# Queues ordered by planned operand times, and an RG-LRU stage with its small work on other engines

## Chip, cores and metric

One Trainium2 chip; the program runs on 8 cores, each with one sequence of the batch. The time is that of the slowest core, in microseconds of device time, from launch to end. Several runs of the kernel before are shown, and one profiled execution, whose trace is that of the slowest core (core 5).

## What is computed

A decoder trunk of two layers over x of 8 sequences x 2048 positions x 1024 channels, in float32 outside the matrix products:

```python
for l in range(2):
    if l == 1: k1, k2, v = shared_kv(h)                  # RMSNorm, product, rotation
    h = h + 0.5 * swiglu_ffn(rmsnorm(h))                 # 1024 -> 2 x 2816 -> 1024
    u = rmsnorm(h)
    h = h + (rglru_block(u) if l == 0 else diff_attn_layer(u, k1, k2, v))
    h = h + 0.5 * swiglu_ffn(rmsnorm(h))
return rmsnorm(h)

def rglru_block(u):
    gate, xb = split(u @ w_in + b_in)                    # 1024 -> 2 x 1024
    xb = causal_conv4(xb)                                # four taps in each channel
    gx, ga = sigmoid(block_diagonal(xb) + gate_b)        # 4 blocks of 256
    a = sigmoid(lam) ** (8 * ga)
    b = sqrt(1 - a * a) * (gx * xb)
    hs = scan(hs_t = a_t * hs_(t-1) + b_t)               # over the 2048 positions
    return (hs * gelu(gate)) @ w_out + b_out
```

The attention has 8 heads with two softmax maps each, (softmax(q1 k1) - lam softmax(q2 k2)) v, causal, a norm per head and an output projection.

## The kernel before

Channels lie on partitions, positions on the free axis; the residual stream stays in on-chip memory as 8 chunks of 128 channels x 2048 positions. Positions go in 4 blocks of 512. Matrix operands are bf16, and weights are cast by the DMAs that GpSimd issues (L386 is the DMA helper, for GpSimd's and SP's alike). Every operation goes through a helper, so that a line names a kind of operation: L348 matmul, L352 transpose, L359 ScalarE activation, L365 and L367 tensor_scalar, L371 scalar_tensor_tensor, L374 tensor_tensor, L381 copy, L666 scan.

`Prog.add` records each operation with the tiles that it reads and writes and finds what it depends on; `Prog.emit` puts a wait on it for each dependence that earlier waits don't cover. Each engine has one queue, served strictly in order, and the order of a queue is simply that in which the Python code calls the helpers. So the overlap is written out by hand: in the feed-forward stages (22 chunks of 128 hidden units in 5 groups) the products are followed by their evictions, and the norm of the next stage is dealt out between them (`NormTail`, and the "deferred" list).

The RG-LRU stage (`emit_rg`) goes in 8 steps s_, each a block of 512 positions and half the channels (4 chunks c). A step has two loops over c. In the first, `gb` of the step before (gate-branch product, gelu, GpSimd product with the scan's result) and `gates` of this one (two products, two tanh on ScalarE, u on VectorE), with a square for the norm on ScalarE and its product with a matrix of ones. In the second, `decay` (three exp, one ln, a GpSimd product), `x_proj` and `conv` of the next step's channel, one chunk of the output projection (`out_mo`), the `scan` of the channel before, and the `cast` of the convolution to bf16 on ScalarE. `x_proj` copies three values of history into the buffer and out of it again, on GpSimd, around the ScalarE identity that fills it; there is one such buffer:

```python
CP("pool", XB[:, 0:3], dv("hist", 3 * ch, 3))
ACT(XB[:, 3:3 + NB], px, AF.Identity, bias=cv("rg_b_in", 8 + ch))
CP("pool", dv("hist", 3 * ch, 3), XB[:, NB:NB + 3])
```

The attention (`emit_attn`) goes over 320 steps (head pair, head, query block, key tile): the two score products of the next step, some matmuls of a "filler" (the projections of the next head pair, at the end the output projection), the score-by-value products of this step, and at the end of a query block an epilogue on VectorE and ScalarE, dealt out over the next four steps. In the last head pair SP reloads the residual (four DMAs, `reload`) and then the output weights (`wo_chunk`, eight DMAs, each scaled to bf16 on VectorE, L365).

Of the kernel before, what the change touches and what calls it, by code (L numbers as in the profile page):

```python
# [22 lines left out]
GRAN = 64  # L23
LAMBDA_INIT = 0.8 - 0.6 * math.exp(-0.3 * 1)
# [35 lines left out]
class Op:  # L60
    __slots__ = ("eng", "fn", "deps", "inc", "semval", "dma_sem", "dma_val", "seq")
# [53 lines left out]
class Prog:  # L115
# [7 lines left out]
    def add(self, eng, fn, reads=(), writes=(), dma=None, n_dma=1):  # L123
# [5 lines left out]
        op.dma_sem = dma  # L129
        op.dma_val = None  # L130
        self.seq += 1
        op.seq = self.seq
        deps = {}

        def add_dep(o):
            if o is None:
                return
            if o.dma_sem is not None:
                key = ("dma", id(o))
            else:  # L140
                if o.eng == eng and eng == "pe":
                    return
                key = o.eng
            cur = deps.get(key)
            if cur is None or o.seq > cur.seq:
                deps[key] = o

        for r in reads:
            for (ar, lo, hi) in r.rngs:
                for g in range(lo // GRAN, (hi - 1) // GRAN + 1):  # L150
                    add_dep(ar.last_w[g])
        for w in writes:
            for (ar, lo, hi) in w.rngs:
                for g in range(lo // GRAN, (hi - 1) // GRAN + 1):
                    add_dep(ar.last_w[g])
                    rd = ar.readers[g]
                    if rd:
                        for o in rd.values():
                            add_dep(o)
        rkey = eng if dma is None else ("dma", id(op))  # L160
        for r in reads:
            for (ar, lo, hi) in r.rngs:
                for g in range(lo // GRAN, (hi - 1) // GRAN + 1):
                    rd = ar.readers[g]
                    if rd is None:
                        rd = ar.readers[g] = {}
                    rd[rkey] = op
# [5 lines left out]
        op.deps = list(deps.values())  # L173
        if dma is not None:
            c = self.dma_count.get(dma, 0) + n_dma
            self.dma_count[dma] = c
            op.dma_val = 16 * c
        self.ops[eng].append(op)
        return op

    def emit(self, nc):
        for e in self.ENGS:
# [85 lines left out]
def build_program(stages=ALL_STAGES):  # L268
# [22 lines left out]
    with ExitStack() as es:  # L291
# [8 lines left out]
        R2_BYTES = 76 * 1024 + 64  # L300
# [46 lines left out]
        def MM(out, lhsT, rhs, start, stop, shared=False):  # L347
            P.add("pe", lambda e: e.matmul(out.ap, lhsT.ap, rhs.ap, start=start, stop=stop, skip_group_check=shared),  # L348
                  reads=[lhsT, rhs], writes=[out])

        def TR(out, in_, ident):
            P.add("pe", lambda e: e.transpose(out.ap, in_.ap, ident.ap), reads=[in_, ident], writes=[out])  # L352
# [4 lines left out]
        def ACT(out, in_, func, bias=0.0, scale=1.0):  # L357
            rd = [in_] + [x for x in (bias, scale) if isinstance(x, Ref)]
            P.add("act", lambda e: e.activation(out.ap, in_.ap, func, bias=_a(bias), scale=_a(scale)),  # L359
                  reads=rd, writes=[out])  # L360

        def TS(eng, out, in0, s1, s2, op0, op1=None):
            rd = [in0] + [x for x in (s1, s2) if isinstance(x, Ref)]
            if op1 is None:
                P.add(eng, lambda e: e.tensor_scalar(out.ap, in0.ap, _a(s1), None, op0), reads=rd, writes=[out])  # L365
            else:
                P.add(eng, lambda e: e.tensor_scalar(out.ap, in0.ap, _a(s1), _a(s2), op0, op1), reads=rd, writes=[out])  # L367

        def STT(eng, out, in0, s, in1, op0, op1):
            rd = [in0, in1] + ([s] if isinstance(s, Ref) else [])  # L370
            P.add(eng, lambda e: e.scalar_tensor_tensor(out.ap, in0.ap, _a(s), in1.ap, op0, op1), reads=rd, writes=[out])  # L371

        def TT(eng, out, in0, in1, op):
            P.add(eng, lambda e: e.tensor_tensor(out.ap, in0.ap, in1.ap, op), reads=[in0, in1], writes=[out])  # L374
# [5 lines left out]
        def CP(eng, out, in_):  # L380
            P.add(eng, lambda e: e.tensor_copy(out.ap, in_.ap), reads=[in_], writes=[out])  # L381

        def DMA(eng, out, in_, sem, reads=(), writes=()):
            oa = out.ap if isinstance(out, Ref) else out
            ia = in_.ap if isinstance(in_, Ref) else in_
            return P.add(eng, lambda e: e.dma_start(out=oa, in_=ia), reads=reads, writes=writes, dma=sem)  # L386
# [12 lines left out]

        def norm_sq(tb, cs):  # L400
            ts = slice(tb * NB, (tb + 1) * NB)
            for c in cs:
                sq = SQ[cnt["sq"] % S.nsq][:, :]
                cnt["sq"] += 1
                ACT(sq, S.HT[:, c, ts], AF.Square)
# [813 lines left out]
```

How the kernel before makes its waits and increments, by code:

```python
            def run(e, engobj):  # L229
                for op in self.ops[e]:
                    todo = waits[id(op)]
                    if op.fn is None:
                        for key, v in todo:
                            engobj.wait_ge(sems[key], v)
                        continue
                    for key, v in todo[1:]:
                        engobj.wait_ge(sems[key], v)
                    ins = op.fn(engobj)
                    if todo:
                        first = ins[0] if isinstance(ins, list) else ins
                        first.wait_op(sems[todo[0][0]], todo[0][1], "sem-ge")
                    if op.dma_sem is not None:
                        for one in (ins if isinstance(ins, list) else [ins]):
                            one.then_inc(sems[op.dma_sem], 16)
                    elif op.inc:
                        ins.then_inc(sems[e], 1)
```

## Time and profile before

| | |
|---|---|
| Runs | 3026.78, 3029.95, 3317.63 us, median 3029.95 |
| Profiled execution | 3027.82 us |
| Span of its trace (slowest core) | 3026.3 us; the eight cores 3017.2 to 3026.3 |
| Mean granted TensorE clock, all cores | 0.948 to 0.955 |
| Busy in the span | TensorE 2695.7, VectorE 1363.5, ScalarE 950.4, GpSimd 373.1 us |

The span runs from the first to the last instruction. The stages follow one another with some overlap: first norm to 44 us, feed-forward to 494, RG-LRU to 907, two feed-forward stages with a turn at 1369 to 1423 us, attention with its projections from 1853 to 2497, the last feed-forward from 2544 on. A stage in which TensorE is busy all the time is bound by it; in the others one looks at what each engine waited for. A line of a table by stretch reads: start and end, length, then the busy time (and instructions) of TensorE, its weight loads, VectorE, ScalarE and GpSimd, then TensorE's granted clock as a share of 2.4 GHz, the DMA engines' share and GB/s. In the rows PE is TensorE, DVE VectorE, ACT ScalarE, POOL GpSimd; R is on-chip memory, EC its small constants, ps PSUM.

### The profile page before, as it was taken

The numbers are of one execution on the slowest core, as the hardware profiler recorded it, in microseconds if no ns is written. First come the engines' busy times: TensorE is split into PE (matmuls) and PEld (weight loads), VectorE is DVE, ScalarE is ACT, GpSimd is POOL, SyncE is SP. The second block draws the span as 40 slices with busy tenths as digits, with TensorE's granted clock in tenths as the row PEclk, the third lists the DMA queues.
The fourth block names the chain that finished last, engine by engine and source line by source line (L and its number), as shares of the span: only waits on it lengthen the run. The fifth ranks groups of instructions, "written<-read, shape, count | busy, mean of one in ns | idle before, by whom it ended". The sixth has DMA issues, their size and how long they took to land.

```text
span 3026.3 us, 33570 instructions; the slowest of 8 cores (3017.2 to 3026.3 us)
## 1 busy us (share of the span) xinstructions
PE 2695.7 (89%) x13792; PEld 1212.9 (40%) x13792; DVE 1363.5 (45%) x2294; ACT 950.4 (31%) x1790; POOL 373.1 (12%) x612
## 2 busy tenths in 40 slices
PE   5999999566569999998999999788889599999997
PEld 2444443122224444443444444345545344444442
DVE  3323445554443433338423444764554444333346
ACT  3011113656562001113011113266667464011113
POOL 1110000222231000000110000111212120110000
PEclk8999999778889999999999999889999799999998
DMA  8545322000014433312542223410101421443202
GB/s 161 53 51 71 40 29 33 9 0 1 0 14 52 43 39 42 42 17 30 53 49 28 29 35 98 108 38 19 33 22 43 139 21 26 52 49 42 31 12 111
DMA packets 230858, 133.59 MB, mean 44 GB/s; under 512 B 187824, under 2 KB 197296, under 8 KB 230576
## 3 DMA queue, kind: packets, MB, share of 16 engines
q0 software_dynamic: 200192, 82.85, 24.0%
q1 hardware_dynamic: 30512, 48.59, 5.0%
q8 instruction: 108, 1.77, 0.2%
q14 instruction: 46, 0.38, 0.0%
HBM read 189.08 MB, written 16.78 MB: 68 GB/s over the span
## 4 chain that ended last, share of the span: by engine, by line
PE 75%; DVE 12%; ACT 7%; DMA 2%; issue 2%; POOL 2%; SPq 1%; DVEq 0%; POOLq 0%; ACTq 0%
PE ps L348 74%; DVE R L371 6%; ACT R L359 5%; DVE R L374 3%; POOL R L374 1%; DVE R L365 1%; DMA R<-xT 1%; DVE R L666 1%; ACT L359 1%; DMA R<-diff_w_o 1%; DVE EC L983 1%; DVE R L367 0%; ACT ps L359 0%; DVE R L965 0%; SPq L386 0%
## 5 line engine op out<-in xcount | busy, mean ns | idle before, releaser
L348 PE MATMUL ps<-R 128*128 128x512 bf16 (+3 forms) x13440 | 2612.3, 355 | 175.1 <-ACT R L359 103.5
L348 PEld LDWEIGHTS ps<-R 128*128 128x128 bf16 (+1 forms) x13440 | 1186.9, 99 | 1581.4 <-DVE R L371 202.3
L359 ACT ACTIVATE R<-ps 128x512 bf16<-128x512 f32 (+2 forms) x1020 | 530.5, 556 | 1605.2 <-PE ps L348 1587.5
L374 DVE TENSOR_TENSOR R<-R,ps 128x512 bf16<-128x512 f32 x352 | 241.9, 688 | 928.2 <-PE ps L348 927.2
L371 DVE SCALAR_TENSOR_TENSOR R<-ps,R 128x512 f32<-128x512 f32 x672 | 464.6, 692 | 295.3 <-PE ps L348 195.9
L371 DVE SCALAR_TENSOR_TENSOR R<-R,EC 128x512 bf16<-128x512 f32 (+2 forms) x480 | 285.3, 647 | 38.9 <-ACT R L359 33.3
L386 POOL DMA_DIRECT2D R<-ffn_w_in x88 | 109.5, 1261 | 1437.6 <-PE ps L348 1436.8
L359 ACT ACTIVATE R<-R 128x512 bf16<-128x512 f32 (+1 forms) x348 | 201.5, 621 | 166.9 <-PE ps L348 107.7
L348 PE MATMUL ps<-R,EC 128*128 128x512 bf16 x224 | 85.6, 438 | 138.3 <-ACT R L359 128.8
L374 DVE TENSOR_TENSOR R<-ps,R 128x512 f32<-128x512 f32 x160 | 103.7, 686 | 141.7 <-PE ps L348 141.7
L374 POOL TENSOR_TENSOR R<-R,EC 128x128 bf16<-128x128 bf16 x256 | 104.9, 426 | 427.1 <-ACT R L359 423.1
L359 ACT ACTIVATE R<-ps,EC 128x512 f32<-128x512 f32 x96 | 65.8, 688 | 130.0 <-POOL R L381 69.4
L348 PEld LDWEIGHTS ps<-R,EC 128*128 128x128 bf16 x224 | 22.0, 98 | 207.2 <-ACT R L359 197.6
L374 POOL TENSOR_TENSOR R<-R 128x512 f32<-128x512 f32 (+1 forms) x64 | 81.6, 1274 | 153.4 <-ACT R L359 153.3
L365 DVE TENSOR_SCALAR R<-R,EC 128x128 bf16<-128x128 f32 (+2 forms) x264 | 66.3, 321 | 46.7 <-DMA R<-diff_w_o 23.5
L965 DVE COPY R<-ps 128x387 f32<-128x387 f32 x64 | 35.8, 559 | 85.8 <-PE ps L348 84.9
L374 DVE TENSOR_TENSOR R<-R 128x512 bf16<-128x512 f32 (+1 forms) x96 | 65.4, 711 | 9.4 <-DMA R<-R 8.5
L386 POOL DMA_DIRECT2D R<-ffn_w_out x88 | 49.7, 680 | 50.4 <-PE ps L348 50.4
L359 ACT ACTIVATE R<-R,EC 128x512 f32<-128x512 f32 x64 | 51.8, 809 | 1.2
L359 ACT ACT_TABLE_LOAD x35 | 44.9, 1283 | 1.7 <-PEq L269 1.1
L367 DVE TENSOR_SCALAR R<-R,EC 128x512 f32<-128x512 f32 x32 | 17.5, 547 | 59.3 <-ACT R L359 59.2
L666 DVE TENSOR_TENSOR_SCAN R<-R,EC 128x512 f32<-128x512 f32 x32 | 41.0, 1280 | 5.6 <-POOL EC L381 4.6
(30 smaller groups left out, 208.8 us busy)
## 6 DMA issues: line engine op xcount, KB each, us to landing
R<-ffn_w_in POOLq DMA_DIRECT2D x88, 512.0 KB, 7.9
R<-ffn_w_out POOLq DMA_DIRECT2D x88, 256.0 KB, 11.2
R<-xT SPq DMA_DIRECT2D x4, 2048.0 KB, 26.9
h_spill<-R SPq DMA_DIRECT2D x4, 2048.0 KB, 7.6
R<-R SPq DMA_DIRECT2D x256, 32.0 KB, 1.9
R<-h_spill SPq DMA_DIRECT2D x4, 2048.0 KB, 14.6
outT<-R SPq DMA_DIRECT2D x4, 2048.0 KB, 7.0
R<-rg_w_in POOLq DMA_DIRECT2D x2, 2048.0 KB, 28.2
```

Of the source, the lines that this page charges most:

```text
L348: P.add("pe", lambda e: e.matmul(out.ap, lhsT.ap, rhs.ap, start=start, stop=stop, skip_group_check=shared), reads=[lhsT, rhs], writes=[out])
L359: P.add("act", lambda e: e.activation(out.ap, in_.ap, func, bias=_a(bias), scale=_a(scale)), reads=rd, writes=[out])
L365: P.add(eng, lambda e: e.tensor_scalar(out.ap, in0.ap, _a(s1), None, op0), reads=rd, writes=[out])
L367: P.add(eng, lambda e: e.tensor_scalar(out.ap, in0.ap, _a(s1), _a(s2), op0, op1), reads=rd, writes=[out])
L371: P.add(eng, lambda e: e.scalar_tensor_tensor(out.ap, in0.ap, _a(s), in1.ap, op0, op1), reads=rd, writes=[out])
L374: P.add(eng, lambda e: e.tensor_tensor(out.ap, in0.ap, in1.ap, op), reads=[in0, in1], writes=[out])
L386: return P.add(eng, lambda e: e.dma_start(out=oa, in_=ia), reads=reads, writes=writes, dma=sem)
L666: P.add("dve", lambda e: e.tensor_tensor_scan(u.ap, a_.ap, u.ap, h0.ap, ALU.mult, ALU.add), reads=[a_, u, h0], writes=[u])
L965: P.add("dve", lambda e, src=src, dst=dst: e.tensor_copy(dst.ap.rearrange("p a b -> p (a b)"), src.ap), reads=[src], writes=[dst])
L983: P.add("dve", lambda e: e.tensor_reduce(s4.ap, SQF[:, :, :].ap, mybir.AxisListType.X, ALU.add), reads=[SQF[:, :, :]], writes=[s4])
```

## The change

Two things. First, `emit` now begins with `schedule`, which gives each engine's queue a new order before waits are set. Each operation carries an estimated cost (time on its engine) and lat (time until others see its result), set in the helpers. The planner walks through time: for every engine it looks at the next not yet placed operations of its queue (LOOK of them, and no more than REACH behind the oldest one left in the whole program), takes the one that can start first by the planned ends of what it depends on, with program order deciding between those that can start within SLACK of the engine's next free moment, and of the engines' choices places the earliest. SP's operations, GpSimd's DMAs, operations with a function table on ScalarE, and TensorE's writes to one PSUM bank keep program order among themselves. Two score products of a step stay next to each other ("glue").

Second, in the RG-LRU stage: the history and state copies go from GpSimd to VectorE; there are two convolution buffers (paid for with the second rstd buffer); three of four casts and the norm's squares go to GpSimd; the four gate-branch products of the step before come ahead of the gates; decay is split in two, with one term placed in the fourth channel's convolution buffer; and evictions are called one channel later.

```diff
+LOOK = {"pe": 96, "act": 24, "dve": 24, "pool": 16, "sp": 1}
+REACH = 600
+SLACK = 0.12
...
+    def schedule(self):
+        everything = sorted((op for e in self.ENGS for op in self.ops[e]), key=lambda o: o.seq)
...
+            if op.eng == "sp":
+                keys.append("sp")
+            elif op.dma_sem is not None:
+                keys.append("pooldma")
+            if op.table is not None:
+                keys.append("table")
+            for (ar, lo, hi) in op.banks:
+                keys.append(("bank", lo // 2048))
...
+        def find(e):
...
+                st = max(t, nxt[e])
+                key = (max(st, nxt[e] + SLACK), op.seq)
+                if top is None or key < top[0]:
+                    top = (key, st, op)
+                if st <= nxt[e] + SLACK:
+                    break
+            return top
...
+            for e in self.ENGS if follow is None else ():
+                top = find(e)
+                if top is not None and (pick is None or (top[1], top[2].seq) < (pick[1], pick[2].seq)):
+                    pick = top
+            key, st, op = pick
...
+            if op.table is not None and op.table != table:
+                table = op.table
+                cost += 1.4
+            nxt[e] = st + cost
+            end = st + cost + op.lat
+            if op.dma_sem is not None:
+                fifo = max(fifo, st + cost) + op.lat - 2.0
+                end = fifo + 2.0
...
     def emit(self, nc):
+        self.schedule()
...
+                  reads=[lhsT, rhs], writes=[out], cost=max(0.057, width(rhs) * 0.00042), lat=0.18)
...
+                  reads=rd, writes=[out], cost=0.08 + 0.00083 * width(in_) + 0.1 * (len(rd) - 1), table=TABLE.get(func))
+
+        def ew(eng, r):
+            return 0.07 + width(r) * (0.00222 if eng == "pool" else 0.00104)
...
+                         cost=1.2 if eng == "pool" else 0.1, lat=2.0 + size / 170.0)
...
+        def norm_sq1(tb, c, eng="act"):
...
+            if eng == "act":
+                ACT(sq, h, AF.Square)
+            else:
+                TT(eng, sq, h, h, ALU.mult)
...
-        rg_xb = BS(8192, F32, (NB + 4,))
+        rg_xb = [BS(6144, F32, (NB + 4,)), BS(8256, F32, (NB + 4,))]
...
+            S.nrstd = 1
...
-                CP("pool", XB[:, 0:3], dv("hist", 3 * ch, 3))
-                ACT(XB[:, 3:3 + NB], px, AF.Identity, bias=cv("rg_b_in", 8 + ch))
-                CP("pool", dv("hist", 3 * ch, 3), XB[:, NB:NB + 3])
+                ACT(rg_xb[c % 2][:, 3:3 + NB], px, AF.Identity, bias=cv("rg_b_in", 8 + ch))
...
+                CP("dve", XB[:, 0:3], dv("hist", 3 * ch, 3))
                 TS("dve", xc, XB[:, 0:NB], cv("rg_conv_w", ch), cv("rg_conv_b", ch), ALU.mult, ALU.add)
+                CP("dve", dv("hist", 3 * ch, 3), XB[:, NB:NB + 3])
...
+            def cast(s_, c, eng="pool"):
...
+            def m_of(c):
+                return (rg_m[0], rg_m[1], rg_xc[3], rg_m[0])[c][:, :]
...
-                CP("pool", h0, rg_u[c][:, NB - 1:NB])
+                CP("dve", h0, rg_u[c][:, NB - 1:NB])
...
-                for c in range(4):
-                    if s_ > 0:
-                        gb(s_ - 1, c)
+                for kind, c in (("b",0),("b",1),("c",3),("b",2),("b",3),("g",0),("g",1),("g",2),("g",3)):
...
-                        norm_sq((s_ - 3) // 2, [4 * ((s_ - 3) % 2) + c])
+                        ones.append(norm_sq1((s_ - 3) // 2, 4 * ((s_ - 3) % 2) + c, "pool"))
...
-                    decay(s_, c)
                     if s_ + 1 < NS:
                         x_proj(s_ + 1, c)
+                    decay1(s_, c)
...
+                    if c > 0:
+                        decay2(s_, c - 1)
```

## Rows read from the trace of the kernel before

**Rows 1.** The page: busy shares; TensorE's busy tenths in 40 slices.

```profile
PE 2695.7 (89%) x13792; PEld 1212.9 (40%) x13792; DVE 1363.5 (45%) x2294; ACT 950.4 (31%) x1790; POOL 373.1 (12%) x612
...
PE   5999999566569999998999999788889599999997
```

**Rows 2.** Table by stretch: three stages, two turns, one RG step, the tail.

```profile
44.00:494.00 450.00, 450.00 (x2058) 195.15 (x2058) 167.03 (x244) 61.03 (x102) 34.08 (x38) 1.00 0.41 47
494.00:541.00 47.00, 28.86 (x120) 10.19 (x118) 37.42 (x60) 21.31 (x38) 3.18 (x9) 0.91 0.30 45
541.00:907.00 366.00, 225.34 (x833) 85.43 (x834) 174.41 (x227) 225.12 (x338) 101.13 (x154) 0.82 0.03 3
687.00:735.00 48.00, 28.51 (x116) 11.47 (x116) 21.74 (x29) 28.45 (x44) 12.32 (x21) 0.86 0.00 1
...
1369.00:1423.00 54.00, 42.62 (x170) 15.67 (x168) 45.23 (x70) 23.51 (x40) 2.69 (x5) 0.91 0.15 25
...
1880.00:2497.00 617.00, 518.48 (x4141) 293.12 (x4140) 340.96 (x826) 361.11 (x844) 117.50 (x274) 0.91 0.22 55
...
2976.00:3026.30 50.30, 27.71 (x97) 8.90 (x95) 32.87 (x50) 21.07 (x37) 0.00 (x0) 0.75 0.45 167
```

**Rows 3.** Who waited for whom in the RG stage: total us, times, longest.

```profile
PE ps L348 <- ACT R L359: 125.8, 44, 11.0
POOL EC L381 <- DVE R L666: 94.1, 29, 4.0
...
ACT R L359 <- POOL R L381: 58.0, 27, 3.5
```

**Rows 4.** VectorE by kind in four RG steps (640 to 832 us): busy, mean ns | idle before.

```profile
L371 DVE SCALAR_TENSOR_TENSOR R<-R,EC 128x512 f32<-128x512 f32 x48 | 36.1, 752 | 1.7
L666 DVE TENSOR_TENSOR_SCAN R<-R,EC 128x512 f32<-128x512 f32 x16 | 20.5, 1280 | 0.9 <-POOL EC L381 0.9
L371 DVE SCALAR_TENSOR_TENSOR R<-ps,EC,R 128x512 f32<-128x512 f32 x16 | 11.8, 740 | 11.3 <-PE ps L348 11.3
L371 DVE SCALAR_TENSOR_TENSOR R<-ps,R 128x512 f32<-128x512 f32 x17 | 11.8, 692 | 58.5 <-POOL R L374 48.2 <-ACT R L359 10.3
L367 DVE TENSOR_SCALAR R<-R,EC 128x512 f32<-128x512 f32 x16 | 8.8, 547 | 28.0 <-ACT R L359 28.0
L371 DVE SCALAR_TENSOR_TENSOR R<-R,EC 128x512 bf16<-128x512 f32 x8 | 5.9, 736 | 0.0
```

**Rows 5.** VectorE's smallest operations in the whole span, same view.

```profile
L365 DVE TENSOR_SCALAR EC<-EC 128x4 f32<-128x4 f32 x32 | 7.5, 234 | 1.1
...
L592 DVE MEMSET EC<- 128x24 f32 x1 | 0.1, 78 | 0.0
```

**Rows 6.** ScalarE's casts and squares in the four RG steps, same view.

```profile
L359 ACT ACTIVATE R<-R 128x512 bf16<-128x512 f32 x32 | 20.1, 629 | 9.8 <-DVE R L371 9.8
```

**Rows 7.** GpSimd's products and history copies in the four RG steps, same view.

```profile
L374 POOL TENSOR_TENSOR R<-R 128x512 bf16<-128x512 f32 x17 | 21.5, 1263 | 47.5 <-ACT R L359 47.5
...
L381 POOL COPY R<-EC 128x3 f32<-128x3 f32 x16 | 3.0, 186 | 0.0
```

**Rows 8.** VectorE and GpSimd in order of time: start, us, operation, idle before it.

```profile
751.52 0.72 DVE L371 SCALAR_TENSOR_TENSOR R<-R,EC 128x512 bf16<-128x512 f32 x1
751.67 0.63 POOL L381 COPY EC<-R 128x1 f32<-128x1 f32 x1 [3.95 <-DVE R L666]
752.17 0.74 DVE L371 SCALAR_TENSOR_TENSOR R<-ps,EC,R 128x512 f32<-128x512 f32 x1
752.25 1.26 POOL L374 TENSOR_TENSOR R<-R 128x512 f32<-128x512 f32 x1
```

**Rows 9.** Who waited for whom in the attention (1890 to 2497 us).

```profile
ACT EC L359 <- DVE EC L983: 68.7, 22, 25.9
...
PE ps L348 <- ACT R L359: 56.2, 21, 25.6
...
DVE R L365 <- DMA R<-diff_w_o: 23.5, 1, 23.5
```

More of the change, by code:

```diff
@@ L60 @@
 class Op:
-    __slots__ = ("eng", "fn", "deps", "inc", "semval", "dma_sem", "dma_val", "seq")
+    __slots__ = ("eng", "fn", "deps", "inc", "semval", "dma_sem", "dma_val", "seq", "all", "cost", "lat", "table",
+                 "n_dma", "banks", "glue", "follows")
 class Buf:
@@ L121, in __init__, with add @@
         self.seq = 0
-    def add(self, eng, fn, reads=(), writes=(), dma=None, n_dma=1):
+    def add(self, eng, fn, reads=(), writes=(), dma=None, n_dma=1, cost=0.1, lat=0.1, table=None):
         op = Op()
@@ L129, in add @@
         op.dma_sem = dma
+        op.n_dma = n_dma
         op.dma_val = None
+        op.cost = cost
+        op.lat = lat
+        op.table = table
+        op.glue = None
+        op.follows = False
+        op.banks = [r for w in writes for r in w.rngs if w.rngs and r[0].name == "ps"] if eng == "pe" else []
         self.seq += 1
         op.seq = self.seq
[L133 to L146, printed above, removed]
+        found = {}
         for r in reads:
@@ L380, in CP @@
         def CP(eng, out, in_):
-            P.add(eng, lambda e: e.tensor_copy(out.ap, in_.ap), reads=[in_], writes=[out])
+            P.add(eng, lambda e: e.tensor_copy(out.ap, in_.ap), reads=[in_], writes=[out], cost=ew(eng, in_))
         def DMA(eng, out, in_, sem, reads=(), writes=()):
@@ L385, in DMA @@
             ia = in_.ap if isinstance(in_, Ref) else in_
-            return P.add(eng, lambda e: e.dma_start(out=oa, in_=ia), reads=reads, writes=writes, dma=sem)
+            size = 512.0 * int(np.prod((in_ if isinstance(in_, Ref) else out).ap.shape[1:])) * 1e-3
+            return P.add(eng, lambda e: e.dma_start(out=oa, in_=ia), reads=reads, writes=writes, dma=sem,
+                         cost=1.2 if eng == "pool" else 0.1, lat=2.0 + size / 170.0)
         DMA("sp", CVB[:, :], cvec_d, "cvec", writes=[CVB[:, :]])
@@ L420, in norm_n2 @@
             ts = slice(tb * NB, (tb + 1) * NB)
-            rstd = RSTD[tb % 2][:, :]
+            rstd = RSTD[tb % S.nrstd][:, :]
             for gname, dst in gains_dsts:
@@ L724, in emit_rg @@
                         n2_todo.pop(0)()
+                decay2(s_, 3)
+                for fn in ev:
+                    fn()
+                ev = []
                 scan(s_, 3)
-                if s_ + 1 < NS:
-                    cast(s_ + 1, 3)
                 if s_ == NS - 1:
                     next_loads[0]()
+            for fn in ones:
+                fn()
             next_loads[1]()
@@ L1133, in build_program @@
         fence = P.add("sp", None)
-        fence.deps = list(out_ops) + [op for op in P.ops["sp"] if op.dma_sem is not None and op.dma_sem.startswith("spill")]
+        fence.all = list(out_ops) + [op for op in P.ops["sp"] if op.dma_sem is not None and op.dma_sem.startswith("spill")]
         P.emit(nc)
```

239 lines of the change are left out of this document (183 added, 56 removed).

## Prediction

> **What bounds the kernel now.** I read the page's busy shares first, then its slices, then one table by stage, then the waits, the costs of single operations and a few microseconds in order of time. The busy row says that TensorE works 89% of the span, and the slices say where it does not: the digits are 9 in long runs, 5 and 6 from the eighth slice to the twelfth, and 7, 8 and once 5 from the twenty-sixth to the thirty-second [rows 1]. The table by stage names them [rows 2]. A feed-forward stage is TensorE alone: 450 us busy of 450, granted clock 1.00, 2058 matmuls, so 0.2187 us each; no order of the queues can shorten that. The RG-LRU stage (541 to 907 us) has TensorE busy 225 of 366 us at a granted clock of 0.82, between its two levels of 1.2 and 2.4 GHz. The attention (1880 to 2497 us) leaves 617 - 518.5 = 98.5 us idle. The turn from a feed-forward stage to the next (47 - 28.9 = 18.1 us and 54 - 42.6 = 11.4 us) and the tail (50.3 - 27.7 = 22.6 us) leave 52 us more.
>
> One RG step is 48.0 us, and no engine fills it: TensorE 28.5, VectorE 21.7, ScalarE 28.5, GpSimd 12.3 us [rows 2]. So it is bound by waits in queue order. They are seen in the list of who waited for whom [rows 3]: GpSimd's state copy waits 94.1 us for scans at the head of its queue, the identity that fills the single convolution buffer waits 58.0 us for a history copy behind it on that queue, and TensorE waits 125.8 us for ScalarE. The convolution of the next channel therefore starts only when the last channel's is through and GpSimd has come back.
>
> **RG: what is removed and moved.** Per step, from the groups of four steps (640 to 832 us):
> - VectorE now: (36.1 + 20.5 + 11.8 + 11.8 + 8.8 + 5.9) / 4 = 23.7 us [rows 4]. Added: 8 history and 4 state copies of 1 to 3 elements. The trace has no such copy on VectorE; the nearest rows are a memset of 24 elements, 0.078 us, and an operation on 4 elements, 0.234 us [rows 5]. I take 0.15 between them (it reads like the second and computes nothing, like the first): 1.8 us, ends 0.9 and 2.8. New sum 25.5 us.
> - ScalarE: 28.5 us less 3 casts and 4 squares of 0.629 us [rows 2, 6] = 24.1 us. The table switches stay two a step, since the diff keeps the operations that need a table in program order.
> - TensorE: 116 matmuls x 0.2187 = 25.4 us at the full clock, 29.5 at the step's granted 0.86 [rows 2].
> - GpSimd: 8 products of 1.263 us stay, 4 squares at the same price join, and 12 copies leave [rows 7]. A cast of 512 elements on GpSimd is not in the trace: the ends are 0.186 us (its copy of 3 elements) and 1.263 us (its product of as many elements with two inputs). I take 1.0, near the second, which has the same size. So 10.1 + 5.1 + 3 x 1.0 = 18.2 us, ends 15.7 and 18.9.
>
> Were these four independent, a step could fall to about 27 us. The timeline speaks against it [rows 8]. At 751.67 us a GpSimd copy of one element takes 0.63 us where three elements take 0.186; it lasts to the end of the VectorE operation beside it, whose two tensor inputs both lie in SBUF. At 752.25 us a GpSimd product runs beside a VectorE operation that reads one input from PSUM, and takes its usual 1.26 us. So work of the first kind does not overlap, and work of the second does. The Trainium skill's page "SBUF — State Buffer", section "Who interferes with whom", has this as a rule: a VectorE instruction with two SBUF inputs and a GpSimd instruction that reads SBUF exclude each other for a whole instruction, whichever came first. By that rule the change puts work on the wrong engine; the rows agree as far as they go, though none shows a long convolution held up by GpSimd.
>
> VectorE's operations of the first kind are the convolution's three taps, the scan and the norm products: (36.1 + 20.5 + 5.9) / 4 = 15.6 us a step [rows 4]. With GpSimd's 18.2 the two engines need 33.8 us a step one after the other, with everything else beside them. To this I add 4 us for the turn from one step to the next, where gate-branch product, u, tanh and decay hang on each other (1.26 + 0.69 + about 2 us on ScalarE): 38 us. The ends are 27 (nothing excludes anything) and 45 (the new queues wait nearly as the old). The stage is 366 / 48 = 7.6 such steps, so it gains 7.6 x 10 = 76 us, ends 160 and 23.
>
> Costed at nothing: the single rstd buffer (a block's norm products are spread over two steps, 96 us now; without that cover the next Ln would hold ScalarE's queue for up to eight products, some 6 us, twice); the decay term of the third channel in the fourth's convolution buffer (that convolution is the last of its step; uncovered, 1.26 us a step). The weight DMAs on GpSimd and all of SP's keep their order among themselves; they move only past GpSimd's arithmetic, which leaves that engine half idle.
>
> **Attention.** The list of waits shows two things that an order by operand times takes away [rows 9]. The first scaling of the output weights stands in VectorE's queue 23.5 us before its data has come over SP, behind the reload of the residual; the epilogue behind it, ScalarE's wait on that (the longest of 25.9 us) and TensorE's all hang on it. The planner knows that transfer as late and puts ready work ahead: 23 us. What is late next is the output projection itself, which has the rest of the stage to fit in. The other waits of ScalarE for the epilogue's sum on VectorE are 68.7 - 25.9 = 42.8 us; with them TensorE waits on ScalarE for 56.2 - 25.6 = 30.6 us. Of those I take two thirds, 20 us, since the planned times will not hold to the fraction of a microsecond. Together 43 us; ends 98 (all idle) and -20 (plan times wrong, new waits).
>
> **Turns and tail.** Norm products may slide into the gaps between the feed-forward evictions, but the first norm's data and the last output transfer stay: 14 of 52 us, ends 0 and 30. The feed-forward stages: nothing, because TensorE is full; only weights arriving late would show there, and their order is kept.
>
> **Sum.** 76 + 43 + 14 = 133 us off the profiled execution's 3027.8: 2895 us. That execution is 2 us under the median of the runs, 3030.
>
> **Rivals.**
> 1. GpSimd's and VectorE's exclusion costs little because the two phases of a step use them at different times, and attention fills well: 29 us a step and 20 us more in attention, 133 + 7.6 x 9 + 20 = 221 us, 2807. For it: in the tanh phase VectorE has few two-input operations. Against: casts fall among the convolutions. Chance 0.17.
> 2. The exclusion bites both ways: a GpSimd product that starts first holds a convolution tap, and the planner's times, which know nothing of it, leave both queues waiting. 45 us a step, 23 + 43 + 14 = 80 us, 2948. The page of the Trainium skill named above has it so, whichever starts first. Chance 0.14.
> 3. The planner does not do what it says outside RG, because the operands there are mostly ready in program order already: 76 us alone, 2952. The full feed-forward stages speak for it, the 98 us of idle in attention against it. Chance 0.08. With rival 2 as well: 23 us, 3005, chance 0.08.
> 4. Slower. A queue is still served in order, and the plan charges every matmul at the full clock while attention was granted 0.91 [rows 2]. An epilogue operation planned too early on ScalarE then stops the exponentials behind it in every key step. There are 320 such steps; from 0.28 us a step the loss (90 us) eats all that RG and the turns bring, from 0.47 us the kernel is over 2% slower. At the 2 us that each of the 21 epilogue waits costs now, in every second step, it is 320 us against 90, so 3258. Against it: ScalarE and VectorE have slack there (361 and 341 of 617 us busy). Chance 0.05.
>
> **The numbers.** Forecast 0.48, rivals 0.17, 0.14, 0.08, 0.08, 0.05. The range 2795 to 2990 us takes in rivals 1 to 3, the cast and copy ends, and leaves out the slow case, most of the double rival and the far ends. About 2%, some 60 us, is what a measurement of this kernel tells from no change: faster than 2969 holds the forecast, rival 1 and most of 2 and 3, 0.81; within, 0.14; slower, 0.05.
>
> **What the changed profile would show.** RG about 290 us long, with GpSimd busy around 135 us instead of 101 (24 squares and 24 casts more, 54 us, 96 copies of about 0.2 us less); if the exclusion is real, GpSimd's products or VectorE's taps have means clearly above 1.263 and 0.752 us; a mean unchanged at a step near 29 us makes rival 1 right. The wait of VectorE for the output weights is gone, and the waits of ScalarE for the epilogue are short. Attention is near 575 us, the feed-forward stages unchanged to a few microseconds. A feed-forward stage longer by tens of microseconds, or a state where TensorE in RG is the bound, would make the argument wrong.

## The result and the profile after

The changed kernel's profiled execution takes 2928.0 us against 3027.8, and the ratio to the kernel before is 0.9665, 95% interval 0.9623 to 0.9707: 3.35% faster, where the forecast was 4.4% (2895 us). Its four runs have a median of 2965 us because in two of them one half of the chip was granted a lower clock (3003 and 3020 us); the other two took 2926 and 2928, and the ratio, like every time below, is made from such runs alone.

The page's busy shares, TensorE's busy tenths and its granted clock in 40 slices, of the changed kernel:

```profile
PE 2694.1 (92%) x13792; PEld 1196.1 (41%) x13792; DVE 1403.6 (48%) x2390; ACT 924.3 (32%) x1742; POOL 415.2 (14%) x564
...
PE   3999999877799999999999999899988899999997
...
PEclk9999999989999999999999999899999999999998
```

Beside [rows 1] the slices of RG show 7 or more where they showed 5 and 6, and the lowest slice of the attention is an 8 where it was a 5; but the first slice fell from 5 to 3. TensorE's busy time did not change (2694 against 2696 us); its share rose because the span shrank.

To compare the stages, both traces are cut where a feed-forward stage's first and last hidden product (gate times up, on VectorE) starts. These moments exist in every kernel here. Of the kernel before, the start, the first feed-forward stage, RG and attention in this cut (columns as in [rows 2]):

```profile
0.00:54.76 54.76, 23.42 (x63) 6.46 (x64) 21.48 (x33) 25.74 (x44) 8.03 (x13) 0.78 1.07 213
54.76:479.49 424.73, 424.73 (x1956) 186.16 (x1955) 148.32 (x216) 51.35 (x86) 33.20 (x37) 1.00 0.39 44
479.49:924.40 444.91, 286.11 (x1098) 108.66 (x1097) 228.99 (x310) 252.94 (x383) 110.75 (x171) 0.85 0.11 13
...
1838.99:2531.24 692.25, 586.74 (x4426) 318.61 (x4425) 389.70 (x898) 397.04 (x906) 118.56 (x276) 0.92 0.24 60
```

All stretches of the changed kernel:

```profile
0.00:73.20 73.20, 27.43 (x73) 7.78 (x74) 21.50 (x33) 25.51 (x44) 8.03 (x13) 0.91 0.84 166
73.20:508.60 435.40, 429.18 (x1950) 183.84 (x1949) 145.21 (x217) 51.23 (x86) 33.20 (x37) 1.00 0.39 42
508.60:842.80 334.20, 264.33 (x1068) 101.37 (x1067) 286.52 (x403) 224.02 (x337) 148.87 (x118) 0.92 0.13 15
842.80:1288.90 446.10, 440.59 (x2009) 189.27 (x2006) 158.95 (x237) 59.17 (x98) 35.51 (x42) 1.00 0.37 37
1288.90:1336.80 47.90, 45.45 (x203) 18.52 (x202) 41.70 (x66) 26.22 (x42) 6.31 (x8) 1.00 0.50 49
1336.80:1775.10 438.30, 428.98 (x1942) 183.23 (x1942) 166.47 (x249) 55.13 (x90) 32.13 (x37) 1.00 0.32 35
1775.10:2428.10 653.00, 586.09 (x4438) 313.60 (x4438) 387.18 (x901) 398.85 (x909) 119.65 (x276) 0.95 0.26 63
2428.10:2868.70 440.60, 434.36 (x1964) 185.75 (x1964) 154.48 (x230) 58.64 (x97) 31.45 (x35) 0.99 0.30 32
2868.70:2926.50 57.80, 37.70 (x155) 12.72 (x154) 41.59 (x65) 25.54 (x41) 0.00 (x0) 0.86 0.40 145
```

The same cut for the kernels of this study, all from their profiled executions, in us ("FF" is the sum of the four feed-forward stretches; RG and attention hold the turns at their sides, "turn" is the one between the two inner feed-forward stages):

| kernel | time | start | FF | RG | turn | attention | tail |
|---|---|---|---|---|---|---|---|
| before | 3027.8 | 54.8 | 1714.1 | 444.9 | 55.7 | 692.2 | 64.6 |
| after | 2928.0 | 73.2 | 1760.4 | 334.2 | 47.9 | 653.0 | 57.8 |
| e1_no_lat | 2859.8 | 72.5 | 1712.2 | 332.0 | 50.0 | 632.7 | 58.9 |
| e2_start | 2910.2 | 53.9 | 1760.7 | 333.8 | 47.9 | 655.3 | 57.0 |
| e3_rg_alone | 2979.3 | 52.5 | 1714.7 | 403.8 | 54.7 | 687.4 | 64.6 |
| e4_planner_alone | 2934.2 | 73.0 | 1758.4 | 339.0 | 47.9 | 657.4 | 57.0 |
| e5_act | 2919.1 | 72.4 | 1758.1 | 324.8 | 47.9 | 657.4 | 57.0 |
| e6_all | 2836.1 | 54.0 | 1715.2 | 323.8 | 50.0 | 632.3 | 59.3 |
| e7_lat_start | 2842.4 | 53.3 | 1714.2 | 333.9 | 50.0 | 630.1 | 59.5 |
| e8_copies_pool | 2934.1 | 72.3 | 1759.5 | 338.0 | 48.1 | 657.6 | 57.2 |
| e9_no_gpsimd | 2912.1 | 71.9 | 1761.5 | 316.9 | 47.9 | 654.9 | 57.5 |
| e10_pe_in_order | 2955.1 | 53.7 | 1708.6 | 402.2 | 53.8 | 673.2 | 61.9 |
| e11_tap_act | 2859.2 | 52.7 | 1715.9 | 350.2 | 50.0 | 629.8 | 59.0 |
| e12_best | 2822.9 | 53.1 | 1714.5 | 310.8 | 50.0 | 633.6 | 59.4 |

Of e8, e9 and e10 there is one run each. Attention, which e2, e4, e5, e8 and e9 do not edit, lies between 653.0 and 657.6 us in them and the changed kernel, so differences of up to some 5 us in a stretch say little.

After against before: RG -110.7, attention -39.2, turn and tail -14.6, and on the other side feed-forward +46.3 and start +18.4. Of 164.5 us gained, 64.7 were given back where the prediction had booked nothing. In attention the gain is idle time of TensorE (692.2 - 586.7 = 105.5 us before, 653.0 - 586.1 = 66.9 after). In RG its idle time fell by 88.9 us and its busy time by 21.8, with the granted clock at 0.92 instead of 0.85.

### The profile page after: what moved, and what is told of

Same layout as the page of the kernel before. It is cut to its first block, busy times and chain, and to the rows that moved or that the text cites. A ratio compares the mean times of both kernels' runs of the same rounds, so it can differ in the third digit from the quotient of the medians.

```text
span 2926.5 us, 33237 instructions; the slowest of 8 cores (2920.4 to 2926.5 us)
## 1 busy us (share of the span) xinstructions
PE 2694.1 (92%) x13792; PEld 1196.1 (41%) x13792; DVE 1403.6 (48%) x2390; ACT 924.3 (32%) x1742; POOL 415.2 (14%) x564
## 4 chain that ended last, share of the span: by engine, by line
PE 72%; DVE 17%; ACT 5%; DMA 3%; issue 1%; POOL 1%; SPq 0%; DVEq 0%; POOLq 0%; ACTq 0%
PE ps L480 72%; DVE R L513 9%; ACT R L496 4%; DVE R L517 3%; DMA R<-ffn_w_in 2%; DVE R L828 1%; DVE R L505 1%; POOL R L517 1%; DVE R L508 1%; ACT L496 1%; DVE EC L1167 1%; DVE EC L525 1%; DMA R<-diff_w_o 0%; ACT EC L496 0%; DVE R L525 0%
## 5 line engine op out<-in xcount | busy, mean ns | idle before, releaser
L480 PE MATMUL ps<-R 128*128 128x512 bf16 (+3 forms) x13440 | 2656.2, 354 | 180.8 <-ACT R L496 61.1
L480 PEld LDWEIGHTS ps<-R 128*128 128x128 bf16 (+1 forms) x13440 | 1171.3, 98 | 1629.5 <-DVE R L513 281.5
L513 DVE SCALAR_TENSOR_TENSOR R<-ps,R 128x512 f32<-128x512 f32 x672 | 451.8, 690 | 354.6 <-PE ps L480 345.8
L513 DVE SCALAR_TENSOR_TENSOR R<-R,EC 128x512 bf16<-128x512 f32 (+2 forms) x480 | 307.5, 687 | 69.0 <-ACT R L496 66.5
L496 ACT ACTIVATE R<-R 128x512 bf16<-128x512 f32 (+1 forms) x300 | 174.6, 622 | 170.6 <-DVE R L513 89.7
L517 POOL TENSOR_TENSOR R<-R 128x512 bf16<-128x512 f32 (+1 forms) x88 | 120.5, 1385 | 65.6 <-ACT R L496 43.7
L496 ACT ACTIVATE R<-ps,EC 128x512 f32<-128x512 f32 x96 | 64.7, 683 | 57.8 <-PE ps L480 27.6
L828 DVE TENSOR_TENSOR_SCAN R<-R,EC 128x512 f32<-128x512 f32 x32 | 49.6, 1549 | 9.5 <-POOL R L517 9.2
L480 PEld LDWEIGHTS ps<-R,EC 128*128 128x128 bf16 x224 | 21.7, 98 | 67.4 <-ACT R L496 46.3
L496 ACT ACTIVATE EC<-EC 128x4 f32<-128x4 f32 (+2 forms) x67 | 13.9, 207 | 70.7 <-DVE EC L1167 58.9
```

The costliest lines, as they stand in the source:

```text
L480: op = P.add("pe", lambda e: e.matmul(out.ap, lhsT.ap, rhs.ap, start=start, stop=stop, skip_group_check=shared), reads=[lhsT, rhs], writes ...
L828: P.add("dve", lambda e: e.tensor_tensor_scan(u.ap, a_.ap, u.ap, h0.ap, ALU.mult, ALU.add), reads=[a_, u, h0], writes=[u], cost=1.2)
```

## Experiments

### What was given back: e1_no_lat, e2_start, e10_pe_in_order

The trace of the changed kernel shows VectorE and TensorE in an out-projection of the first feed-forward stage (start, length, operation, idle before it):

```profile
138.89 1.29 DVE L513 SCALAR_TENSOR_TENSOR R<-ps,R 128x512 f32<-128x512 f32 x2 [1.56 <-PE ps L480]
...
139.63 2.50 PE L480 MATMUL ps<-R 128*128 128x512 bf16 x10 [0.35 <-DVE R L513]
...
141.74 1.29 DVE L513 SCALAR_TENSOR_TENSOR R<-ps,R 128x512 f32<-128x512 f32 x2 [1.56 <-PE ps L480]
```

Two evictions come together, and TensorE, whose ten matmuls for the next two chunks wait for both banks, idles 0.35 us each time. In the four stretches above it idles 6.2 + 5.5 + 9.3 + 6.2 = 27 us. Its busy time divided by its matmuls also grew, in the first stretch from 424.7 / 1956 = 0.217 us to 429.2 / 1950 = 0.220. That looks like slower matmuls, and the text put on record below takes it so, but the starts of the single matmuls in the trace say otherwise: within a group they lie 0.216 us apart before and after the change. Only around a pause are they further apart (0.73 us over the pause, then 0.23, 0.37 and 0.23), and the profile counts part of that as busy. A pair of chunks takes 2.85 us from eviction to eviction, against 10 x 0.216 = 2.16. Over the four stretches there are as many matmuls as before (7865 and 7868), and what their starts need beyond 0.216 us apiece is 63 us against 16. So the whole loss is pauses.

```diff
-                        if done[k] > t:
-                            t = done[k]
+                        d = done[k] - (o.lat if o.eng == "pe" and e == "pe" else 0.0)
+                        if d > t:
+                            t = d
```

> The changed kernel, but the planner no longer adds the 0.18 us result latency between two TensorE operations. Theory: that latency (more than SLACK) makes the planner take turns between two PSUM banks, so that two chunks of a feed-forward out-projection end together, TensorE waits for their evictions (0.35 us for each pair of chunks in the trace of the changed kernel), and matmuls of two accumulations alternate at 0.220 instead of 0.217 us. Taken away, each of the four feed-forward stretches between first and last hidden product comes back from 435-446 us to 428-431, together 45 us: about 2882 us from 2927. Rival: the stretches are longer because matmuls of neighbouring stages were moved into them; then their sum with the turns stays, and the time is within 10 us of 2927. The start is unchanged in both.

Measured: 2859.8 us (runs from 2856.6 to 2859.8), 68 us less than the changed kernel. The feed-forward sum is 1712.2, as before the change, and the same place reads

```profile
140.67 4.70 PE L481 MATMUL ps<-R 128*128 128x512 bf16 x21
141.09 0.69 DVE L514 SCALAR_TENSOR_TENSOR R<-ps,R 128x512 f32<-128x512 f32 x1 [0.39 <-PE ps L481]
...
142.17 0.69 DVE L514 SCALAR_TENSOR_TENSOR R<-ps,R 128x512 f32<-128x512 f32 x1 [0.39 <-PE ps L481]
...
143.25 0.69 DVE L514 SCALAR_TENSOR_TENSOR R<-ps,R 128x512 f32<-128x512 f32 x1 [0.39 <-PE ps L481]
```

There is one eviction each 1.08 us (five matmuls), and TensorE has no pause. So the planner's result latency between TensorE operations, 0.18 us against a SLACK of 0.12, was the cause: every next matmul of an accumulation counted as not yet startable, one of another bank as startable, and the planner alternated. The rival (work moved in from the neighbours) is out: turn and tail changed by 2 and 1 us, and the stretches hold about as many matmuls (7850). The size was not expected: attention gained 20 us more from the same edit.

The start of the changed kernel, TensorE in order of time:

```profile
27.24 1.01 PE L480 MATMUL ps<-R 128*128 128x512 bf16 x2 [6.34 <-DMA R<-ffn_w_in]
42.97 1.46 PE L480 MATMUL ps<-R 128*128 128x512 bf16 x3 [14.71 <-DMA R<-ffn_w_in]
```

Two of 32 feed-forward matmuls run, and the other 30 wait 14.7 us for weights while the norm matmuls of blocks 1 to 3 stand behind them. The second experiment holds them back behind the first norm's last matmul (`hold`), for the planner alone:

```diff
+        op.behind = self.hold if eng == "pe" else None
...
-            extra[id(op)] = [last[k] for k in keys if k in last]
+            extra[id(op)] = [last[k] for k in keys if k in last] + ([op.behind] if op.behind is not None else [])
...
+        P.hold = P.ops["pe"][-1]
```

> The changed kernel, but for the planner alone every TensorE operation after the first norm depends on that norm's last matmul, so that the 32 feed-forward matmuls which the plan puts ahead of the norms of blocks 1 to 3 (and which wait 14.7 us for their weights) go behind them. Theory: the plan takes transfers one after another at 170 GB/s while they share the engines, and the start lost 18 us to it (first hidden product at 73.2 us instead of 54.8): 2909 us from 2927, first hidden product near 55 us. Rival: the start is bound by the arrival of x and the weights whatever the order; then the first hidden product moves less than 5 us.

Measured: 2910.2 us (2907.0 to 2910.9), first hidden product at 53.9 us:

```profile
43.03 4.22 PE L482 MATMUL ps<-R,EC 128*128 128x512 bf16 x8 [3.64 <-ACT R L498]
47.07 7.30 PE L482 MATMUL ps<-R 128*128 128x512 bf16 x33
```

The norm's last eight matmuls come at 43 us and the feed-forward runs through from 47, as in the kernel before. The transfers were not slower (from 35 to 45 us the DMA moved 286 and 139 GB/s in the changed kernel, 280 and 133 here); the plan had put work that depends on one of them ahead of work that did not.

TensorE's queue alone in program order, the others planned:

```diff
-LOOK = {"pe": 96, "act": 24, "dve": 24, "pool": 16, "sp": 1}
+LOOK = {"pe": 1, "act": 24, "dve": 24, "pool": 16, "sp": 1}
```

> The changed kernel with a look-ahead of 1 on TensorE alone: its queue in program order, the others planned. Theory: TensorE's new order is what harmed the feed-forward stages and the start, so their sum goes from 1760 back to about 1715 us and the start to 55; but RG's and attention's gains come from TensorE's order as well, so that RG is near 385 and attention near 680 us: about 2950 us. Rival: in RG the order of ScalarE's, VectorE's and GpSimd's queues is what counts; RG stays within 15 us of 334, about 2900 us or less.

Measured: 2955.1 us, feed-forward 1708.6, start 53.7, RG 402.2, attention 673.2. It came out as the theory said, with RG longer than the 385 us expected: the losses go, and with them 68 of RG's 111 us and 20 of attention's 39. The order of TensorE's queue is where most of the change lies, in both directions. RG's 402.2 us are those of the next experiment, 403.8, in which no queue is planned. So in RG the planned order of the other queues brings nothing that shows while TensorE's stays as it was.

### What brought RG's gain: e3_rg_alone, e4_planner_alone

```diff
-LOOK = {"pe": 96, "act": 24, "dve": 24, "pool": 16, "sp": 1}
+LOOK = {"pe": 1, "act": 1, "dve": 1, "pool": 1, "sp": 1}
```

> The changed kernel with a look-ahead of 1 on every engine: queues in program order, so only the edits of the RG-LRU stage remain. Theory: the RG edits (two buffers, history on VectorE, squares and casts on GpSimd, gate branch first) bring most of the 111 us that the RG stretch gained, say 70, and lose nothing in feed-forward and start: 2957 us. Rival: in program order VectorE and GpSimd stand in each other's way more than the planned order does, and the RG edits alone bring less than 40 us: above 2985 us. Attention stays at its 692 us stretch in both.

Measured: 2979.3 us, RG 403.8 (-41), the other stretches within 5 us of before. That lies between the two, at the rival's edge: the edits alone bring 41 us, not 70.

The other half, with the whole RG code of before under the planner (the diff shows the lines of the buffers, copies, casts and squares; the order of the calls goes back too):

```diff
-        rg_xb = [BS(6144, F32, (NB + 4,)), BS(8256, F32, (NB + 4,))]
+        rg_xb = BS(8192, F32, (NB + 4,))
...
-                CP("dve", XB[:, 0:3], dv("hist", 3 * ch, 3))
...
+                CP("pool", XB[:, 0:3], dv("hist", 3 * ch, 3))
...
-                    CP(eng, rg_xcb[c][:, :], rg_xc[c][:, :])
...
+                ACT(rg_xcb[c][:, :], rg_xc[c][:, :], AF.Copy)
...
-                        ones.append(norm_sq1((s_ - 3) // 2, 4 * ((s_ - 3) % 2) + c, "pool"))
...
+                        norm_sq((s_ - 3) // 2, [4 * ((s_ - 3) % 2) + c])
```

> The planner on the RG-LRU code of before (one buffer, history copies on GpSimd, casts and squares on ScalarE). Theory: the planner alone cannot get past the single convolution buffer and brings some 40 us in RG, 39 in attention and 14 in turns and tail, and loses 46 in the feed-forward stages and 18 at the start: about 2995 us. Rival: the order alone is what RG lacked and the edits add little: RG gains 80 us or more, 2955 us or less.

Measured: 2934.2 us twice, RG 339.0 (-106). Three of its waits in RG (columns as in [rows 3]):

```profile
PE ps L480 <- ACT R L496: 55.0, 38, 4.5
...
ACT R L496 <- POOL R L525: 18.6, 15, 2.4
...
POOL EC L525 <- DVE R L819: 7.4, 5, 2.6
```

The theory fell and the rival stands: the planner alone brings nearly all of what both together bring (-111). The single convolution buffer and the history copies on GpSimd were a bound only in the old order. In the planned order GpSimd's state copy waits 7.4 us for scans instead of 94.1, and ScalarE 18.6 us for GpSimd's copies instead of 58.0 [rows 3]. With the planner, the RG edits are worth some 5 us there and 6 in all, which is hardly more than the stretches differ by anyway.

### What bounds RG now: e5_act, e9_no_gpsimd, e8_copies_pool, e11_tap_act

VectorE by kind in the changed kernel's RG stage, 620 to 790 us, columns as in [rows 4]:

```profile
L513 DVE SCALAR_TENSOR_TENSOR R<-R,EC 128x512 f32<-128x512 f32 x60 | 55.0, 916 | 1.5
L828 DVE TENSOR_TENSOR_SCAN R<-R,EC 128x512 f32<-128x512 f32 x20 | 30.6, 1529 | 0.2
L508 DVE TENSOR_SCALAR R<-R,EC 128x512 f32<-128x512 f32 x19 | 16.6, 873 | 0.5
L513 DVE SCALAR_TENSOR_TENSOR R<-ps,EC,R 128x512 f32<-128x512 f32 x19 | 13.9, 744 | 2.1 <-PE ps L480 2.1
...
L513 DVE SCALAR_TENSOR_TENSOR R<-R,EC 128x512 bf16<-128x512 f32 x10 | 11.8, 1191 | 2.9 <-ACT R L496 2.9
L525 DVE COPY EC<-R 128x3 f32<-128x3 f32 x20 | 10.9, 543 | 0.2
L525 DVE COPY R<-EC 128x3 f32<-128x3 f32 x19 | 6.5, 341 | 2.4 <-ACT R L496 2.3
L525 DVE COPY EC<-R 128x1 f32<-128x1 f32 x19 | 2.9, 154 | 0.7
```

GpSimd in the same window, columns as in [rows 7]:

```profile
L517 POOL TENSOR_TENSOR R<-R 128x512 bf16<-128x512 f32 x39 | 53.2, 1376 | 26.2 <-ACT R L496 13.6 <-DVE R L513 8.6 <-DVE R L828 3.7
L517 POOL TENSOR_TENSOR R<-R 128x512 f32<-128x512 f32 x20 | 28.2, 1422 | 14.6 <-ACT R L496 14.6
L525 POOL CAST R<-R 128x512 bf16<-128x512 f32 x15 | 14.7, 978 | 37.6 <-DVE R L513 37.6
```

The taps have gone from 0.752 to 0.916 us, the scan from 1.280 to 1.529, the first tap from 0.547 to 0.873 and the norm products (bf16 out) from 0.736 to 1.191, while the operation with a PSUM input is as before, 0.744 [rows 4]. GpSimd's products have gone from 1.263 to 1.376 and 1.422 [rows 7]. The fifth experiment takes squares and casts off GpSimd:

```diff
-            def cast(s_, c, eng="pool"):
+            def cast(s_, c, eng="act"):
...
-                        ones.append(norm_sq1((s_ - 3) // 2, 4 * ((s_ - 3) % 2) + c, "pool"))
+                        ones.append(norm_sq1((s_ - 3) // 2, 4 * ((s_ - 3) % 2) + c, "act"))
```

> The changed kernel with all casts and the norm's squares in RG on ScalarE again; the planner and the other RG edits stay. Theory: an RG step of the changed kernel (35 us from scan to scan) is bound by VectorE and GpSimd excluding each other: there taps take 0.92 us instead of 0.75, scans 1.53 instead of 1.28, the first tap 0.87 instead of 0.55. Without 8.4 us of squares and casts a step on GpSimd these means come back to within 0.1 us of their old ones, ScalarE goes from 24 to 28 us a step, and the step falls to about 31 us: RG stretch 334 to 304 us, 2897 us from 2927. Rival: the step is bound by the chain from gate to scan; then 4.4 us more on ScalarE lie on that chain, the stretch stays at 334 us or grows, 2927 to 2960 us, while the means still fall.

Measured: 2919.1 us (ratio to the kernel before 0.9649, 0.9621 to 0.9677), RG 324.8: 9 us instead of 30. The means fell only in part (taps 0.889, first tap 0.685, scan 1.324 us): GpSimd's eight products of a step are enough to hold VectorE up. The ninth takes those away as well:

```diff
-                TT("pool", hg_of(s_, c), rg_u[c][:, :], g, ALU.mult)
+                TT("dve", hg_of(s_, c), rg_u[c][:, :], g, ALU.mult)
...
-                TT("pool", u, u, m, ALU.mult)
+                TT("dve", u, u, m, ALU.mult)
```

> The fifth experiment (casts and squares on ScalarE), and the two products of each channel in RG on VectorE too, so that GpSimd does no arithmetic in that stage. Theory: the long means of the fifth experiment (taps 0.89 us, first tap 0.69, scan 1.32, history copies 0.53 and 0.41) are waits for GpSimd; they come back to 0.75, 0.55, 1.28 and 0.16, VectorE has 25.5 + 8 x 0.69 = 31 us of own work a step, and the RG stretch stays within 10 us of the fifth's 325. Rival: the means are long for a reason within VectorE's own queue; then they stay, the 5.5 us a step come on top, and the stretch is about 365 us.

Measured: 2912.1 us, RG 316.9. VectorE in the same window:

```profile
L513 DVE SCALAR_TENSOR_TENSOR R<-R,EC 128x512 f32<-128x512 f32 x63 | 47.3, 751 | 1.3
L828 DVE TENSOR_TENSOR_SCAN R<-R,EC 128x512 f32<-128x512 f32 x22 | 28.2, 1280 | 0.2
...
L508 DVE TENSOR_SCALAR R<-R,EC 128x512 f32<-128x512 f32 x20 | 11.6, 578 | 0.7
L513 DVE SCALAR_TENSOR_TENSOR R<-R,EC 128x512 bf16<-128x512 f32 x11 | 8.2, 745 | 2.2 <-ACT R L496 2.2
L525 DVE COPY EC<-R 128x1 f32<-128x1 f32 x22 | 3.4, 154 | 0.8
L525 DVE COPY R<-EC 128x3 f32<-128x3 f32 x20 | 3.3, 164 | 1.0 <-ACT R L496 0.9
L525 DVE COPY EC<-R 128x3 f32<-128x3 f32 x20 | 3.2, 162 | 0.1
```

Every mean is back (taps 0.751, scan 1.280, first tap 0.578, norm products 0.745, copies 0.154 to 0.164). So it was GpSimd's work that held VectorE's operations up. VectorE does eight products more a step (8 x 0.686 = 5.5 us) and the stage is 8 us shorter than with GpSimd's help. Not separated is how much of these 8 us is due to a product being shorter on VectorE (0.69 us, against 1.45 and 1.52 on GpSimd in the fifth experiment), which shortens every chain through it. The same window by engine, first the changed kernel, then the fifth, then the ninth experiment (columns as in [rows 2]):

```profile
620.00:790.00 170.00, 135.64 (x564) 54.79 (x563) 153.42 (x206) 117.88 (x178) 92.63 (x74) 0.93 0.00 1
```

```profile
620.00:790.00 170.00, 136.17 (x576) 54.71 (x576) 150.24 (x213) 137.75 (x215) 62.99 (x43) 0.96 0.04 4
```

```profile
620.00:790.00 170.00, 142.66 (x594) 55.54 (x595) 150.98 (x261) 141.64 (x219) 1.23 (x1) 0.95 0.03 4
```

VectorE is busy for 153, 150 and 151 of 170 us in all three. In the first two part of it is waiting inside an operation, which the profile counts as busy. No engine is full in the ninth (TensorE 143, ScalarE 142), and what bounds RG there is open.

The eighth puts the history and state copies back on GpSimd (`CP("pool", ...)` in conv and scan, two buffers kept):

> The changed kernel with the history and state copies on GpSimd again, two buffers kept. In the changed kernel's RG stage these copies take 0.54, 0.34 and 0.15 us on VectorE, 4.2 us a step, where 0.15 each is what they take undisturbed. Theory: most of that is waiting for GpSimd, so VectorE loses 4 us a step but GpSimd gains 12 instructions that wait the same way: RG stretch within 10 us of 334. Rival: VectorE's own time sets the step, and the stretch falls by 20 us or more, to 314 or less.

Measured: 2934.1 us, RG 338.0, 4 us longer: the theory's side. On which engine these copies stand matters little under the planner.

The sixth and seventh experiments are in the next part. The eleventh adds to the sixth

```diff
-                TS("dve", xc, XB[:, 0:NB], cv("rg_conv_w", ch), cv("rg_conv_b", ch), ALU.mult, ALU.add)
+                ACT(xc, XB[:, 0:NB], AF.Identity, bias=cv("rg_conv_b", ch), scale=cv("rg_conv_w", ch))
```

> The sixth experiment (all three) with the convolution's first tap on ScalarE (a scale and a bias per channel) instead of VectorE. Theory: VectorE, busy 88% in RG with its waits for GpSimd, sets the step; it loses 4 x 0.69 us of 35, ScalarE gains 4 x 0.81 on 81% busy: RG stretch 324 to about 310 us, 2822 us from 2836. Rival: ScalarE becomes the bound, 28.5 + 3.2 us of work in a step with waits between; the stretch is 324 us or more, 2836 us or more.

Measured: 2859.2 us, RG 350.2, 26 us longer than the sixth's: the rival's side. VectorE's load was not all that set the step. Between 620 and 790 us VectorE is busy for 131.8 us, against 146.0 in the sixth, and its taps now wait 14.8 us for ScalarE, which makes their input. Whether that is all of the 26 us (the extra operation also stands ahead of exponentials in ScalarE's queue) was not taken further.

### Together: e6_all, e7_lat_start, e12_best

e7 joins the edits of e1 and e2; e6 adds that of e5; e12 adds that of e9.

> The first two experiments together, RG as in the changed kernel: 2859 - 18 = 2841 us, in both theories. Beside the sixth it tells what casts and squares on ScalarE bring when the planner is right on TensorE.

> The first two experiments and the fifth together: no latency between TensorE operations, start held behind the norms, casts and squares on ScalarE. Theory: the gains add up, since they lie in different stages: 2859 - 18 - 30 = 2811 us. Rival: with TensorE planned tighter the RG stage is bound otherwise, and ScalarE's casts cost there: RG stretch 332 us or more, 2842 us or more.

> The sixth experiment with the products of RG on VectorE too: no latency between TensorE operations, start behind the norms, no GpSimd arithmetic in RG. Theory: what the ninth saved in RG against the fifth (325 to 317 us) comes on top: 2836 - 8 = 2828 us, and RG near 316. Rival: with TensorE planned tighter VectorE's 31 us of own work a step is the bound and the stretch stays at 324 us or more, 2836 us or more.

Measured: e7 2842.4 us (ratio 0.9399, 0.9377 to 0.9422), e6 2836.1 (0.9374, 0.9334 to 0.9414), e12 2822.9 (0.9329, 0.9302 to 0.9357; four runs from 2822.3 to 2823.8). The gains of start and latency add up (2841 us expected). Casts and squares on ScalarE bring RG 10 us there, against the sixth's forecast of 30, so that its 2836 us lie between its theory and its rival. Leaving GpSimd idle in RG brings 13 more, against 8. e12 beats both kernels: it has the planner, right on TensorE, and of the RG edits the two buffers, the copies on VectorE and the order, but no arithmetic on GpSimd in RG.

## Why the prediction was right, and where it was wrong

**The step that failed** is "The feed-forward stages: nothing, because TensorE is full", and with it "the first norm's data ... stay". Feed-forward took 46.3 us more and the start 18.4 more. Each of the four stretches became 10 to 16 us longer, 46 together; a feed-forward stage longer by tens of microseconds is what the prediction's last sentence names as a sign against it. A full engine gains nothing from a new order, but the prediction took that to mean that it cannot lose. It asked whether the weights would come late, and not whether the planner would leave the order alone. What it needed was in the diff: lat=0.18 for a matmul, SLACK = 0.12, and a rule that prefers what can start within SLACK. By these a matmul never follows its own accumulation while another bank is open. e1 and e2 give both sums back. The total came out as near as it did because these losses met gains that were larger than forecast: without the two losses the sum would have been off by 32 us on the other side.

**RG, 76 us.** The stretch gained 110.7 us: 74.4 between the first and the last scan of a fourth channel (305.4 to 231.0 us), 15.6 before them and 20.7 behind them. Over the first six steps between such scans a step fell from 45.7 us on average to 34.3, where the prediction had 48 and 38. So the size of this term was near for the steps, and the rest lies in the turns at the stage's ends. The way to the 38 us is not confirmed. Its frame was the serial sum of VectorE's two-input work and GpSimd's, 33.8 us. e9 shows the exclusion, and the prices held: the cast came to 0.978 us (1.0 taken), the copies undisturbed to 0.154 to 0.164 (0.15 taken). But e5 takes three casts and four squares, 8.1 us by the prediction's prices, off that sum, and the mean step falls by only 1.2 us, to 33.1. That the sum lay so near the measured step is therefore partly luck. What the trace shows is VectorE nearly full with its waits inside operations, 34.8 and 32.2 us of the steps of 35.6 and 35.9 us from 735.78 to 771.36 and 807.28 us. No run measures the 4 us for the turn of a step by itself. Too narrow was the list of what excludes: the first tap and the copies, with one tensor input, are held up too. The Trainium skill's page "SBUF — State Buffer", section "Who interferes with whom", counts copies and tensor_scalar among those that can contend, when they run in a mode that uses both ports. The trace agrees that they do contend (0.578 us against 0.873); no run here shows the mode. The waits named as the bound were the right ones, as they shrink when the order alone changes. The remedy named for them was wrong: e4 has neither the second buffer nor the copies on VectorE and gains 106 us.

**Attention, 43 us.** It gained 39.2, and the first of the two terms is where it was named. The list of waits in attention (1780 to 2420 us), after, against [rows 9]:

```profile
ACT EC L496 <- DVE EC L1167: 58.9, 26, 4.1
...
PE ps L480 <- ACT R L496: 23.7, 17, 3.1
...
PE ps L480 <- DVE R L517: 17.3, 15, 5.1
...
DVE R L505 <- DMA R<-diff_w_o: 5.9, 4, 3.0
```

Of the kernel before (1890 to 2497 us) one further row is needed:

```profile
PE ps L348 <- DVE R L374: 31.1, 19, 11.5
```

The wait for the output weights fell from 23.5 to 5.9 us, and the longest of ScalarE's waits for the epilogue, 25.9 us, is gone; these two are the term of 23 us. The second term, 20 us from the other waits for the epilogue, is not borne out: those of ScalarE did not become shorter (58.9 us in 26 against 42.8 in 21), and TensorE's for ScalarE without the longest fell from 30.6 to about 20 us. A further 13.8 us came off TensorE's wait for VectorE's products (31.1 to 17.3), which the prediction had not named. That the total matches is thus in part luck, and it hides something: with the latency right, the planner brings 59 us there.

**Turns and tail, 14 us.** The turn between the inner feed-forward stages and the tail gained 7.8 + 6.8 = 14.6. The match is partly luck: the forecast covered the turn in front of RG as well, which the table counts in RG.

**The rivals.** Rival 1 (the exclusion costs little) is out: the taps' mean rose from 0.752 to 0.916 us and the step is not 29 us. Rival 2 (the exclusion eats the gain) is half there: it acts as described, and yet the step fell to 34.3 us. Rival 3 is out, since attention gained 39 us with the planner and 5 without it (e3). Rival 4 is out for attention, but its thought, that a plan whose times are wrong leaves a queue blocked, came true on TensorE at the start, which the prediction had not looked at.

## What to carry to other kernels

A planner that reorders queues will also reorder the engine that is already full, so price its effect there first: compare its assumed latency between operations of one engine with its threshold for "ready", and check which transfers it takes for early. Before moving small work to another engine to relieve a queue, try the order alone; here it brought 106 of 111 us. Work moved to GpSimd is not free for VectorE: here it lengthened VectorE's operations, and the stage was fastest with no arithmetic on GpSimd (317 us against 325 and 334, and 311 against 324).

## What the runs showed of the hardware

A VectorE tensor_scalar with one tensor input, 128x512 in float32, takes 0.55 to 0.58 us with GpSimd idle (e12, e9) and 0.87 on average with GpSimd busy (the changed kernel); copies of three elements go from 0.16 to 0.34 and 0.54 us, and a scan from 1.28 to 1.53. An operation that reads one input from PSUM stays at 0.74. The profile counts the longer time as busy time. It also counts as busy a part of TensorE's pauses: a pair of chunks whose pause shows as 0.35 us of idle time took 0.69 us more than its matmuls need, while matmuls that alternate between two accumulations start 0.216 us apart, like those of one accumulation.
